# The place of two vector pieces and the order of the loads in the middle of a one-layer encoder

## The edit

On VectorE `woA_piece(2)` moves from the middle of P3 to just ahead of `woA_piece(3)`; `normal_probs(0)` moves behind two `ya_lo_rows` and a corner. On the DMA queue, which issues in order, all three loads of `xr` come ahead of the eight `woB` loads, with the waits that they have.

```diff
-            for n, t in enumerate(IN_ORDER["P4"]):
-                if n in (1, 3):
-                    i = n // 2
-                    sp.wait_ge(wo_split, 3 + i)
-                    sp.dma_start(xr[i][:], xt[i]).then_inc(x_in[i], 16)
+            for i in range(2):
+                sp.wait_ge(wo_split, 3 + i)
+                sp.dma_start(xr[i][:], xt[i]).then_inc(x_in[i], 16)
+            sp.wait_ge(prod_done, in_at("P3", 3))
+            sp.dma_start(xr[2][:], xt[2]).then_inc(x_in[2], 16)
+            for t in IN_ORDER["P4"]:
                 sp.wait_ge(prod_done, in_at("P4", t))
                 for g in range(KV):
                     row = DA + (g * G + t) * DH
                     sp.dma_start(woB_raw[t][g * DH:(g + 1) * DH, :], w_out[row:row + DH, :]).then_inc(block_in[t], 16)
-            sp.dma_start(xr[2][:], xt[2]).then_inc(x_in[2], 16)
...
             d_to_lo("D4", 3)
-            woA_piece(2)
             in_weight_lo("P4", 0)
...
             corner("P4", 2)
-            normal_probs(0)
-            corner("P4", 3)
             ya_lo_rows(2)
             ya_lo_rows(3)
+            corner("P4", 3)
+            normal_probs(0)
+            woA_piece(2)
             woA_piece(3)
             ya_lo_rows(4)
```

## What the kernel has to compute

```python
h = rms_norm(x, mix_norm_g)
u_a, v_a, q, k, v = jnp.split(h @ w_in, splits, axis=-1)
y_a = rms_norm(spatial_gating(u_a, v_a, ...), group_norm_g[:D_A])
y_b = rms_norm(window_sink_attention(q, k, v, sinks, rel_bias), group_norm_g[D_A:])
x = x + jnp.concatenate([y_a, y_b], axis=-1) @ w_out
h = rms_norm(x, ffn_norm_g)
x = x + (silu(h @ w_gate) * (h @ w_up)) @ w_down
return rms_norm(x, final_norm_g)
```

## Where the time went without the edit

| what | value |
|---|---|
| median of 3 runs | 925.67 us |
| profiled execution, its own time | 925.67 us |
| its span | 923.9 us |
| TensorE busy | 911.9 us (99%) |
| VectorE busy | 583.3 us (63%) |
| ScalarE busy | 430.6 us (47%) |
| GpSimd busy | 403.1 us (44%) |
| TensorE's longest waits: for the low parts of the gate (`ya`) | 1.7 us, once |
| for the normalised probabilities (`S`) | 1.6 us, once |

### Profiler output for the unedited kernel

The page is one execution under the profiler, slowest core; times in us unless marked ns, Lnnn a source line. Parts: engine busy times, 40 slices in busy tenths (PEclk is TensorE's granted clock), DMA queues, the critical chain, the costliest instruction groups (busy, mean ns, idle before and its releaser), DMA issues.

```text
span 923.9 us, 11960 instructions
## 1 busy us (share of the span) xinstructions
PE 911.9 (99%) x4229; PEld 748.4 (81%) x4229; DVE 583.3 (63%) x777; ACT 430.6 (47%) x836; POOL 403.1 (44%) x392
## 2 busy tenths in 40 slices
PE   9999999899999999999999999999999999999997
PEld 7888887677878878888888888888888888888885
DVE  5659679977677886364653644746446676544753
ACT  6657448766556543333433333324334454444451
POOL 1459733631234388466585574945754000000022
PEclk9999999999999999999999999999999999999999
DMA  9797453211232352735527346274467996656543
GB/s 335 240 258 224 121 168 99 70 69 69 92 119 87 115 183 84 240 97 184 180 95 239 112 162 198 77 239 130 143 207 261 361 375 187 202 185 203 185 140 132
DMA packets 151487, 158.56 MB, mean 172 GB/s; under 512 B 27576, under 2 KB 109060, under 8 KB 151428
## 3 DMA queue, kind: packets, MB, share of 16 engines
q1 hardware_dynamic: 150756, 157.40, 52.7%
q10 hardware_dynamic: 672, 0.40, 0.1%
HBM read 117.26 MB, written 40.50 MB: 171 GB/s over the span
## 4 chain that ended last, share of the span: by engine, by line
PE 90%; DVE 5%; issue 3%; ACT 1%; POOL 1%; DMA 1%; DVEq 0%; POOLq 0%; ACTq 0%
PE ps L857 28%; PE ps L859 28%; PE ps L858 28%; PE ps L1123 1%; PE ps L976 1%; PE ps L1051 1%; PE ps L1028 1%; PE ps L1040 1%; DMA A22s<-in_w_gate 1%; DVE ya L1896 0%; DVE P_lo L2102 0%; DVE S L2012 0%; DVE woB_lo L2026 0%; PE ps L881 0%; ACT S L1458 0%
## 5 line engine op out<-in xcount | busy, mean ns | idle before, releaser
L2102 DVE TENSOR_TENSOR P_lo<-P_raw,P_hi 128x512 fp32r<-128x512 f32 x132 | 119.7, 923 | 83.5 <-ACT P_hi L1552 76.2
L857 PE MATMUL ps<-T_hi,P_hi 128*128 128x512 f32 x352 | 137.1, 389 | 0.0
L858 PE MATMUL ps<-T_lo,P_hi 128*128 128x512 f32 x352 | 136.9, 389 | 0.0
L859 PE MATMUL ps<-T_hi,P_lo 128*128 128x512 f32 x352 | 136.9, 389 | 0.0
L801 POOL TENSOR_TENSOR wd<-wd 128x256 f32<-128x256 f32 x88 | 81.3, 924 | 92.7 <-DMA wd<-in_w_down 87.6
L857 PE MATMUL ps<-rb_hi,ra_hi 128*128 128x512 f32 x308 | 119.8, 389 | 0.0
L858 PE MATMUL ps<-rb_lo,ra_hi 128*128 128x512 f32 x308 | 119.8, 389 | 0.0
L859 PE MATMUL ps<-rb_hi,ra_lo 128*128 128x512 f32 x308 | 119.8, 389 | 0.0
L1666 ACT ACTIVATE ra_hi<-ra 128x512 fp32r<-128x512 f32 x77 | 48.7, 633 | 98.3 <-DMA rb<-w_down_T 60.6
L647 POOL TENSOR_SCALAR late<-late 128x1 f32<-128x1 f32 x12 | 5.8, 479 | 193.4 <-ACT junk L1734 178.3
L2198 DVE TENSOR_TENSOR ra_lo<-ra,ra_hi 128x512 fp32r<-128x512 f32 x77 | 55.4, 720 | 36.5 <-ACT ra_hi L1666 36.3
(11 more groups left out here) (276 smaller groups left out, 2023.4 us busy)
## 6 DMA issues: line engine op xcount, KB each, us to landing
wd<-in_w_down SPq DMA_DIRECT2D x44, 256.0 KB, 3.3
w_down_T<-wd SPq DMA_DIRECT2D x22, 512.0 KB, 4.6
ra<-act_S SPq DMA_DIRECT2D x44, 256.0 KB, 2.7
rb<-w_down_T SPq DMA_DIRECT2D x44, 256.0 KB, 3.0
act_S<-Q SPq DMA_DIRECT2D x33, 256.0 KB, 3.7
ra<-act_A SPq DMA_DIRECT2D x33, 256.0 KB, 4.7
rb<-in_w_down SPq DMA_DIRECT2D x33, 256.0 KB, 5.3
P_raw<-in_w_gate SPq DMA_DIRECT2D x22, 256.0 KB, 3.7
```

The costliest lines, as they stand in the source:

```text
L857: mm(dst, lhs[0], rhs[0], start=start, stop=False, skip_group_check=onto)
L858: mm(dst, lhs[0], rhs[1], start=False, stop=False, skip_group_check=onto)
L859: return mm(dst, lhs[1], rhs[0], start=False, stop=stop, skip_group_check=onto)
L2102: tt(w_l[p, m][:], src[:], w_h[p, m][:].bitcast(F32), ALU.subtract).then_inc(w_split, 1)
```

## Forecast, written ahead of the run

TensorE was taken to bound the kernel, busy in 911.9 of 923.9 us. The old 925.7 us plus 5.9 us of TensorE standing still for row block 1's probabilities gave 931.6 us, range 929.0 to 935.0.

## On the chip

The kernel now needs 1.1% more time.

The changed kernel took 935.79 us (median of 4 runs, 935.67 to 936.11) against 925.72 us before: ratio 1.011, interval 1.0094 to 1.0126. It is 10.1 us slower; 931.6 us was forecast, with 935.0 us as the upper end. The profiled execution took 935.74 us, its span is 933.9 us, and TensorE was busy in 914.3 us of it.

A forecast was written before the change was run, and what follows sets the result against it.

The forecast's parts named there:

- VectorE's new order leaves the first output product within half a microsecond of its old time: At the first output product: both weight pieces end near 162.5 us, about as before, so it starts within half a microsecond.
- The low parts of the gate: On VectorE, in its short wait for the exponentials: two low parts, 3.29 us beside GpSimd, should cost about 1.2 us.
- the two pieces of the group-A weights: On VectorE: the moved output-weight piece costs up to 2.3 us, as its neighbour did; both end near 162.5 us.
- Block 0 of the weights lands near 172.5 us, so ScalarE starts on it 9.5 us later: DMA and ScalarE queues: 2.62 MB from 163 us at about 296 GB/s delays block 0's high part from 163.03 by 9.5 us.
- The transposes of row block 1 start 5.9 us later: On TensorE: 7.1 us left after ScalarE's idle 2.42, less VectorE's 1.2 us lag, makes TensorE stand still some 5.9 us.
- Nothing behind gives it back, so the sum ends there: After the transposes of row block 1: TensorE is full, so the 5.9 us stays whole in the total.
- The way to a faster kernel that was named: Loads landing by 166 us would be hidden by slack, and quicker low parts could end TensorE's 1.7 us wait: 924.0 us.
- the wait of TensorE for the gate: On TensorE around the change: a 1.7 us wait for the gate's low parts, which quicker low parts could end.

## Review

### Why the prediction was right in its cause and wrong in its size

The main cause is the order of the loads. The new order puts the eight loads of the attention weights behind two loads of x that wait for pieces of VectorE, so ScalarE, whose queue has the first of these weights ahead of the exponentials of row block 1, stood still for 11.66 us, and TensorE for 8.55 us. With only the loads turned round, the weights first, the kernel took 926.86 us, and the changed kernel 935.79 us; with the new order of loads and the old order on VectorE it took 934.53 us. Delays below are counted in each trace from one common mark, the start of the maxima of row block 0 on VectorE, because the first loads of a run arrive earlier or later from trace to trace.

- *VectorE's new order leaves the first output product within half a microsecond of its old time* missed by as much again: the product came 1.04 us late, and with the weights loaded first, but VectorE's new order kept, the kernel took 1.05 us more than before. The low parts of the gate fell from 3.29 to 1.28 us, as forecast, and the two pieces of the group-A weights took 2.27 us each, within the 2.3 us forecast. The term left out is the normalisation of block 0: in its new place beside GpSimd's multiplies it took 2.25 us in place of 1.22. Those 1.03 us are about the delay, as the moved piece's 2.27 us and the 2.0 us saved on the low parts nearly cancel. A weight piece, too, took 1.28 us without GpSimd at work. The Trainium skill ("SBUF — State Buffer", Who interferes with whom) says that VectorE and GpSimd share one pair of ports as an exclusive lock; the trace agrees that VectorE is slower beside GpSimd, 2.27 against 1.28 us, and doesn't show the lock itself.
- *Block 0 of the weights lands near 172.5 us, so ScalarE starts on it 9.5 us later* was the first large step that failed. ScalarE started on it at 174.75 us, 12.15 us later than before. About 1.0 us of the miss came from VectorE's pieces, which ended 1.04 us late and held the loads back: with the new loads and the old order on VectorE it was 11.13 us. The rest, 1.6 us, lies in the transfers. The prediction reckoned 2.62 MB at 296 GB/s, a rate read from a burst of two loads of x and one block of weights, but this stream had three blocks of weights. In the slices from 168.25 to 175 us, where only weights moved, the rate was 219 to 251 GB/s, 236 on average, after a first slice at 350; loads of x moved at 360 to 415. The weights come in loads of 64 partitions, those of x in 128. The Trainium skill ("SBUF — State Buffer", Door 1: the DMA port swizzle) says that the rate hangs on how many of 16 ports the partitions reach, and that the two halves of 64 lie on different ports; the lower rate agrees with that, but no run here changed the shape of a load.
- *The transposes of row block 1 start 5.9 us later* came out as 7.96 us. The chain was the one forecast: 12.15 us for the weights, less 2.42 us in which ScalarE had stood idle, as reckoned, less 1.77 us (1.2 reckoned) by which the transposes follow the exponentials sooner, as VectorE is free to normalise.
- *Nothing behind gives it back, so the sum ends there* was the second large step that failed. Nothing was given back, but 2.62 us, which the sum put at nothing, were added before the next transposes. While TensorE waited its clock fell to 0.50, 1.2 of 2.4 GHz, and it was at 0.50 from 183.4 to 189 us. The Trainium skill ("TensorE: Matmul & The Clock Gate", Part 1) says that the clock of an idle TensorE is halved; the trace agrees, with four transposes at 1.11 us against 0.66. With TensorE kept at work by 32 more matmuls the clock stayed at 1.00 and the stage was 1.81 us shorter. The other 0.81 us are the other side of the sooner transposes: ScalarE still has two pieces of the weights between the exponentials and its copy of the transposed probabilities, and TensorE, with its clock at 1.00, waited 0.69 us for that copy and 0.17 us for VectorE's next probabilities.
- The sum in measured terms: 7.96 us to the transposes (1.0 of it through VectorE's order), 1.81 for the clock and 0.81 for the waits behind, less 0.15 to the end, are 10.4 us, where 5.9 was forecast and the medians differ by 10.1.
- The way to a faster kernel that was named, loads hidden by 166 us and the wait of TensorE for the gate gone, did not come true even with the weights loaded first: that wait was still 1.36 us and the time 926.86 us.

What stays open: how much of the lower rate is the shape of the loads; how much the clock costs in the time, as the kernel with 32 more matmuls took 935.28 us, only 0.5 us less, and the 1.81 us stand in the traces alone; and what late weights cost when no queue is blocked by them. With the piece of block 0 moved behind the exponentials the time was 929.91 us, but then three pieces blocked ScalarE's next copy.

### What to carry to other kernels

In a DMA queue that issues in order, a load with a late wait delays every load behind it: put the loads whose waits end early, and that head another engine's queue, first. Price a stream of loads by the rate of that kind of load, not of a mixed burst. When a forecast has TensorE stand still for several microseconds, allow for a lower clock behind it (1.81 us here), and look at which engine's copy is then late in its turn. A piece of work moved beside another engine's can take longer there, so price it in its new place.

### What the runs showed of the hardware that was not expected

The length of a wait alone did not tell whether TensorE's clock fell. It was at 0.50 behind waits of 8.55 us (the changed kernel), 6.94 us (the new loads with the old order on VectorE) and 3.15 us (the piece of block 0 moved behind the exponentials), and stayed at 1.00 behind one of 3.01 us (VectorE's new order with the old loads). It also fell after a wait of 1.66 us: with the new loads and the old order on VectorE, the granted clock was 0.50 from 167.2 to 170.2 us and the matmuls of the first output product took 0.63 us there, where in the kernel before the clock stayed at 1.00 and they at 0.39 us after a wait of the same length. In the kernel with the new loads it cost nothing, since TensorE waited 6.94 us afterwards anyway. And loads of 64 partitions of 4 KB rows moved at 236 GB/s with the DMA engines fully busy, loads of 128 partitions of the same row size at up to 415 GB/s; they read different tensors, so the shape is the likely reason and not a shown one.
